# Forgetting attention on one Trainium2 core: the softmax denominator moves from the value product to GpSimd, and high and low values share one stationary tile

## The chip, the cores and the metric

The kernel runs on one core of one Trainium2 chip. The metric is the device time of one execution in microseconds (us), as the median of several runs. TensorE (PE) multiplies matrices, VectorE (DVE), ScalarE (ACT) and GpSimd (POOL) work element by element, and SyncE (SP) issues most of the transfers. PEld is TensorE's weight load.

## The reference, cut to what matters

One layer of a hybrid decoder: a prompt of 2048 tokens and eight sampled sequences of four tokens, each through differential attention (branch a) and forgetting attention (branch b), then gates and output projections. The change touches branch b on the prompt alone, with eight heads of 64 channels:

```python
def _forgetting_attn(q, k, v, F_q, F_k, q_pos, k_pos):
    s = jnp.einsum('bqhd,bkhd->bhqk', q, k, preferred_element_type=jnp.float32) * (DH_B ** -0.5)
    s = s + jnp.swapaxes(F_q, 1, 2)[..., :, None] - jnp.swapaxes(F_k, 1, 2)[..., None, :]
    s = jnp.where(q_pos[:, None] >= k_pos[None, :], s, NEG_INF)
    p = jax.nn.softmax(s, axis=-1)
    return jnp.einsum('bhqk,bkhd->bqhd', p.astype(v.dtype), v)
```

For every query the kernel needs two sums over the keys: of p times v, and of p alone (the denominator).

## The kernel before, in words

The program is a row of stages: projections, score maxima and gates, differential attention, forgetting attention (`attention_b`, from about 1855 to 2221 us), the sampled rows, and the merge. Accuracy is kept by splitting each float32 factor into a high part, rounded to the type of the fast matmul, and a low part, the remainder; a product then takes three matmuls (high by high, high by low, low by high).

`attention_b` walks through 160 steps. For each of eight heads (u) and four groups of 512 queries (g), a step takes two key tiles of 128 keys (kt and kt + 1). Scores stand with keys on partitions and queries along the columns. A full step is 2 x 512 = 1024 columns wide; the two steps on the diagonal of each group are 512 + 384 = 896 and 256 + 128 = 384 columns wide. A head has 12 full steps, four of 896 and four of 384, in all 17408 columns.

One step goes through four engines:

- TensorE: `scores(n)` makes the scores in PSUM with two matmuls per tile (L1996, L1997) and on the diagonal a mask product (L1999). It runs two steps ahead of the values (AHEAD).
- ScalarE: exp from PSUM into `pf` (L1943), which has four buffers (PR).
- VectorE: `cast(n)` copies `pf` into `p_hi` (L1955), then `low(n)` makes `p_lo = pf - p_hi` (L1960). Both read SBUF only and write SBUF.
- TensorE: three matmuls per tile into `acc` (L2030 to L2032). The stationary tile `v_hi` is 128 wide: 64 columns of values and 64 columns of ones, so rows 64 to 127 of `acc` receive the denominator; `p_hi` and `p_lo` both go through it. The third matmul multiplies the 64 columns of `v_lo` by `p_hi`.

At a group's end ScalarE copies `acc` to `o_t` (L1933), TensorE transposes it back in four pieces (`turn`, L2008), and VectorE divides (L1967, L1971). SyncE stores the result and loads the operands of a later head.

The order on each engine is written out by hand, and waits on semaphores tie them: `p_done` (exp is there), `split_done` (both parts are there), `pv_done` (the value product is done). GpSimd has one instruction in the whole stage, the fill of `ones` (L1924), which two ScalarE copies (L1937) carry into the two `v_hi` buffers before TensorE starts.

Of the kernel before, what the change touches and what calls it, by code (L numbers as in the profile page):

```python
# [24 lines left out]
P = 128  # L25
F32 = mybir.dt.float32
# [3 lines left out]
ALU = mybir.AluOpType  # L30
ACT = mybir.ActivationFunctionType
# [8 lines left out]
HA, HB, DH, DVA = 4, 8, 64, 128  # L40
# [3 lines left out]
TILES = SEQ // P  # L44
HALF = TILES // 2
GROUP = 4
# [68 lines left out]
def tools(k, ctx, tag):  # L115

    nc = k.nc

    def sb(name, shape, dt=F32):
        return ctx.enter_context(nc.sbuf_tensor(f"{tag}_{name}", shape, dt))  # L120

    def ps(name, shape, dt=F32):
        return ctx.enter_context(nc.psum_tensor(f"{tag}_{name}", shape, dt))

    def sem(name):
        k.sems.append(nc.alloc_semaphore(f"{tag}_{name}"))
        return k.sems[-1]

    return sb, ps, sem
# [1204 lines left out]
def load_b(k, sp, u):  # L1334

    a, s, n = k.att, u % 2, 2 * HA + u
    q_hi, q_lo, k_hi, k_lo = (ap.rearrange("a (b d) s -> (a b) d s", b=2)[n] for ap in (k.q_hi, k.q_lo, k.k_hi, k.k_lo))
    shift, bias = (ap.rearrange("c (u t) p -> u c (t p)", t=TILES)[n] for ap in (k.neg_max, k.bias_row))
    ones = k.pick_rows[0:2]
    q2, k2, qm, km = a.k2[s][:, 0, :], a.k2[s][:, 1, :], a.km[s][:, 0, :], a.km[s][:, 1, :]  # L1340
    for dst, src in ((q2[0:DH], q_hi), (q2[DH:P], q_lo), (k2[0:DH], k_hi), (k2[DH:P], k_hi),
                     (qm[0:DH], q_hi), (qm[DH:DH + 2], shift), (qm[DH + 2:DH + 4], ones),
                     (km[0:DH], k_lo), (km[DH + 2:DH + 4], bias)):
        sp.dma_start(dst.bitcast(F32), src).then_inc(a.b_in[s], 16)
    for dst, src in ((a.v_hi[s], k.v_hi), (a.v_lo[s], k.v_lo)):
        view = src.rearrange("(t p) c -> p t c", p=P)[:, :, W + u * DH:W + (u + 1) * DH]
        sp.dma_start(dst[:, :, 0:DH].bitcast(F32), view).then_inc(a.b_v_in[s], 16)


def load_q(k, sp, h, g, without_shift=False, shift_only=False):  # L1350
# [521 lines left out]
def attention_b(k):  # L1872


    nc, a = k.nc, k.att
    dv = DH
    o_out = k.o_b[0:SEQ].rearrange("(t p) c -> p t c", p=P)
    NGR = TILES // GROUP
    steps = [(u, g, kt) for u in range(HB) for g in range(NGR) for kt in range(0, 4 * g + 4, 2)]
    N, NS = len(steps), len(steps) // HB  # L1880
    AHEAD, PLACES, PR, HR, LATE, OR = 2, 3, 4, 4, 1, 8
    AUG = DH + 4
    tile_width = lambda g, kt: 512 - P * max(0, kt - 4 * g)
    width = lambda n: sum(tile_width(steps[n][1], steps[n][2] + j) for j in range(2))
    ends = [n for n in range(N) if n + 1 == N or steps[n + 1][1] != steps[n][1]]
    group_of = lambda n: steps[n][0] * NGR + steps[n][1]
    with ExitStack() as ctx:
        sb, ps, sem = tools(k, ctx, "att_b")
        ones = sb("ones", [P, TILES, DH])
        pf = sb("pf", [P, PR, 1024])  # L1890
        p_hi, p_lo = sb("p_hi", [P, HR, 1024], F32R), sb("p_lo", [P, HR, 1024], F32R)
        o_t = sb("o_t", [P, 2, 512])
# [1 line left out]
        o = sb("o", [P, OR, GROUP, dv])  # L1894
        s_ps = ps("s_ps", [P, PLACES, 1024])
        acc = ps("acc", [P, 2, 512])
        ones_made, ones_done, s_done, p_done, hi_done, split_done, pv_done = (
            sem(n) for n in ("ones_made", "ones_done", "s_done", "p_done", "hi_done", "split_done", "pv_done"))
        acc_read, turned_done, recip_done, o_done = (sem(n) for n in ("acc_read", "turned_done", "recip_done", "o_done"))
        stored = [sem(f"stored{i}") for i in range(OR)]  # L1900

        with nc.Block() as block:
# [18 lines left out]

            @block.gpsimd
            def _(pool):
                nc.gpsimd.memset(ones[:], 1.0).then_inc(ones_made, 1)  # L1924

            @block.scalar
            def _(act):
                def take(m):
                    G = group_of(m)
                    act.wait_ge(pv_done, m + 1)  # L1930
                    if G >= 2:
                        act.wait_ge(turned_done, G - 1)
                    nc.scalar.activation(o_t[:, G % 2, :], acc[:, G % 2, :], ACT.Copy).then_inc(acc_read, 1)  # L1933

                act.wait_ge(ones_made, 1)
                for s in range(2):
                    nc.scalar.activation(a.v_hi[s][:, :, dv:P], ones[:], ACT.Copy).then_inc(ones_done, 1)  # L1937
                for n in range(N):
                    w = width(n)
                    act.wait_ge(s_done, n + 1)  # L1940
                    if n >= PR:
                        act.wait_ge(split_done, n - PR + 1)
                    nc.scalar.activation(pf[:, n % PR, 0:w], s_ps[:, n % PLACES, 0:w], ACT.Exp).then_inc(p_done, 1)  # L1943
                    if n - LATE in ends:
                        take(n - LATE)
                take(N - 1)

            @block.vector
            def _(dve):
                def cast(n):  # L1950
                    w = width(n)
                    dve.wait_ge(p_done, n + 1)
                    if n >= HR:
                        dve.wait_ge(pv_done, n - HR + 1)
                    nc.vector.tensor_copy(p_hi[:, n % HR, 0:w], pf[:, n % PR, 0:w]).then_inc(hi_done, 1)  # L1955

                def low(n):
                    w = width(n)
                    dve.wait_ge(hi_done, n + 1)
                    nc.vector.tensor_tensor(p_lo[:, n % HR, 0:w], pf[:, n % PR, 0:w], p_hi[:, n % HR, 0:w].bitcast(F32),  # L1960
                                            ALU.subtract).then_inc(split_done, 1)

                def finish(m):
                    G = group_of(m)
                    view = acc[:, G % 2, :].rearrange("p (j c) -> p j c", j=GROUP)
                    dve.wait_ge(turned_done, G + 1)
                    nc.vector.reciprocal(recip[:, G % 2, :], view[:, :, dv]).then_inc(recip_done, 1)  # L1967
                    dve.wait_ge(recip_done, G + 1)
                    if G >= OR:
                        dve.wait_ge(stored[G % OR], 16 * (G // OR))  # L1970
                    nc.vector.tensor_tensor(o[:, G % OR, :, :], view[:, :, 0:dv],  # L1971
                                            recip[:, G % 2, :].unsqueeze(2).to_broadcast([P, GROUP, dv]), ALU.mult).then_inc(o_done, 1)

                for n in range(N):
                    cast(n)
                    low(n)
                    if n - LATE - 1 in ends:
                        finish(n - LATE - 1)
                finish(N - 1)

            @block.tensor
            def _(pe):
# [21 lines left out]
                def turn(m):  # L2004
                    G = group_of(m)
                    pe.wait_ge(acc_read, G + 1)
                    for j in range(GROUP):
                        last = nc.tensor.transpose(acc[:, G % 2, j * P:(j + 1) * P], o_t[:, G % 2, j * P:(j + 1) * P], k.ident[:])  # L2008
                    last.then_inc(turned_done, 1)

                pe.wait_ge(ones_done, 2)
                for n in range(AHEAD):
                    scores(n)
                for n, (u, g, kt) in enumerate(steps):
                    if n + AHEAD < N:
                        scores(n + AHEAD)
                    if n - LATE in ends:
                        turn(n - LATE)
                    s, G = u % 2, group_of(n)
                    if n % NS == 0:  # L2020
                        pe.wait_ge(a.b_v_in[s], 32 * (u // 2 + 1))
                    pe.wait_ge(split_done, n + 1)
                    if kt == 0 and G >= 2:
                        pe.wait_ge(o_done, G - 1)
                    at = 0
                    for j in range(2):
                        w = tile_width(g, kt + j)
                        hi, lo = p_hi[:, n % HR, at:at + w], p_lo[:, n % HR, at:at + w]
                        out = acc[:, G % 2, 512 - w:512]
                        nc.tensor.matmul(out, a.v_hi[s][:, kt + j, :], hi, start=kt + j == 0, stop=False, skip_group_check=True)  # L2030
                        nc.tensor.matmul(out, a.v_hi[s][:, kt + j, :], lo, start=False, stop=False, skip_group_check=True)
                        last = nc.tensor.matmul(acc[0:dv, G % 2, 512 - w:512], a.v_lo[s][:, kt + j, 0:dv], hi, start=False, stop=False,  # L2032
                                                skip_group_check=True)
                        at += w
                    last.then_inc(pv_done, 1)
                turn(N - 1)


# [713 lines left out]
```

## Time and profile before

| what | value |
|---|---|
| median of three runs | 2807.65 us (2806.07 to 2812.7) |
| profiled execution's own time | 2808.91 us |
| its span | 2807.3 us |
| TensorE busy | 2617.9 us, 93% |
| VectorE busy | 1546.4 us, 55% |
| ScalarE busy | 951.1 us, 34% |
| GpSimd busy | 186.0 us, 7% |
| GpSimd's work in the stage of the change | one memset of 0.95 us |

The busy time of a matmul holds its latency, so neighbouring matmuls overlap in the records: what one costs in a row of them is the distance from its start to the next one's start. Shares are averages over the span; what a change in one stage is worth is read inside that stage. A wait is named by its engine and by what ended it.

### The profile page before, as it was taken

Reading aid. Unit: us, or ns where it says so; the run is one execution under the profiler, and the core shown is the slowest. Engines: PE = TensorE matmul, PEld = TensorE weight load, DVE = VectorE, ACT = ScalarE, POOL = GpSimd, SP = SyncE. Lnnn points to the kernel's source line nnn. Section 1 sums busy time; section 2 is a strip of 40 time slices with the busy share of each in tenths; the row PEclk is TensorE's granted clock in tenths of the full one; section 3 lists DMA queues with packets and bytes.
Section 4 is the critical chain, followed back from the end, with each engine's and each line's share of the span. In section 5 each row is a group of like instructions: output and inputs, shape, how many; then the busy total and the mean of one; then the engine's idle time right before and its main releaser. Section 6 shows DMA issues by size and latency. Waiting matters only on the chain. (4 is left out here: it accounts for less than half of the span.)

```text
span 2807.3 us, 34615 instructions
## 1 busy us (share of the span) xinstructions
PE 2617.9 (93%) x12699; PEld 2005.5 (71%) x12699; DVE 1546.4 (55%) x2460; ACT 951.1 (34%) x1525; POOL 186.0 (7%) x182
## 2 busy tenths in 40 slices
PE   4999999995999989999999999989999786899998
PEld 1688888873777767777777677767777653788886
DVE  3322144645345546666777377767777545555553
ACT  3011112233222227774000477754444323222221
POOL 0000001220012210000000200000000000000000
PEclk9999999997999999999999999999999988999999
DMA  7454555543554276653444966435564396344331
GB/s 274 175 207 178 192 180 163 167 119 118 173 158 152 80 192 159 154 147 106 121 123 116 201 136 136 103 72 108 100 122 84 99 331 239 126 134 134 134 123 47
DMA packets 285790, 413.03 MB, mean 147 GB/s; under 512 B 77689, under 2 KB 169433, under 8 KB 276090
## 3 DMA queue, kind: packets, MB, share of 16 engines
q1 hardware_dynamic: 275190, 379.34, 47.3%
q10 hardware_dynamic: 9404, 31.73, 3.1%
q8 instruction: 84, 1.38, 0.2%
q0 software_dynamic: 1056, 0.13, 0.1%
q14 instruction: 56, 0.46, 0.1%
HBM read 273.60 MB, written 137.52 MB: 146 GB/s over the span
## 5 line engine op out<-in xcount | busy, mean ns | idle before, releaser
L1579 DVE TENSOR_REDUCE max_neg_top<-max_s_ps 128x1 f32<-128x1024 f32 (+7 forms) x384 | 349.1, 913 | 169.7 <-PE max_s_ps L1637 113.7
L740 PE MATMUL proj_z<-first_km,h_hi 128*128 128x512 f32 (+1 forms) x600 | 239.9, 400 | 0.0
L740 PE MATMUL proj_z<-first_km,h_lo 128*128 128x512 f32 (+1 forms) x600 | 236.5, 394 | 0.0
L740 PE MATMUL proj_z<-first_v,h_hi 128*128 128x512 f32 (+1 forms) x600 | 235.0, 392 | 0.0
L1943 ACT ACTIVATE att_b_pf<-att_b_s_ps 128x1024 f32<-128x1024 f32 (+2 forms) x160 | 141.0, 899 | 144.4 <-PE att_b_s_ps L1997 77.2
L1540 ACT ACTIVATE max_s_ps<-max_s_ps,max_neg_top 128x128 f32<-128x128 f32 (+2 forms) x192 | 161.0, 838 | 72.5 <-DVE max_neg_top L1579 72.0
L1960 DVE TENSOR_TENSOR att_b_p_lo<-att_b_pf,att_b_p_hi 128x1024 fp32r<-128x1024 f32 (+2 forms) x160 | 170.5, 1065 | 5.5
L740 PE MATMUL proj_z<-proj_w_hi,h_hi 128*128 128x512 f32 x384 | 151.2, 394 | 0.0
L740 PE MATMUL proj_z<-proj_w_hi,h_lo 128*128 128x512 f32 x384 | 149.8, 390 | 0.0
L740 PE MATMUL proj_z<-proj_w_lo,h_hi 128*128 128x512 f32 x384 | 149.6, 389 | 0.0
L1782 DVE SCALAR_TENSOR_TENSOR att_a_pc<-att_a_pf,keep_neg_lam 128x512 f32<-128x512 f32 (+3 forms) x160 | 107.0, 669 | 74.9 <-ACT att_a_pf L1765 74.5
L989 POOL TENSOR_TENSOR proj_rstd<-proj_rstd,keep_neg_half 128x8 f32<-128x8 f32 (+1 forms) x68 | 112.4, 1653 | 472.7 <-DVE proj_rstd L1195 472.7
L1115 ACT ACTIVATE proj_z_sb<-proj_z 128x512 f32<-128x512 f32 (+1 forms) x68 | 40.6, 597 | 302.3 <-PE proj_z L740 302.3
L1955 DVE CAST att_b_p_hi<-att_b_pf 128x1024 fp32r<-128x1024 f32 (+2 forms) x160 | 97.5, 610 | 80.9 <-ACT att_b_pf L1943 80.7
L740 PEld LDWEIGHTS proj_z<-first_km,h_lo 128*128 128x128 f32 (+1 forms) x600 | 111.2, 185 | 28.4
L740 PEld LDWEIGHTS proj_z<-first_v,h_hi 128*128 128x128 f32 (+1 forms) x600 | 111.3, 185 | 26.3
L740 PEld LDWEIGHTS proj_z<-first_km,h_hi 128*128 128x128 f32 (+1 forms) x600 | 111.4, 186 | 24.5
L1632 PE MATMUL max_s_ps<-map_k,map_q 128*128 128x512 f32 (+2 forms) x320 | 117.8, 368 | 11.8 <-ACT max_s_ps L1540 11.8
L1534 ACT ACTIVATE max_out<-max_z 128x512 f32<-128x512 f32 (+1 forms) x54 | 32.0, 593 | 267.4 <-PE max_z L1661 255.8
L1193 DVE TENSOR_REDUCE proj_ss<-proj_sq 128x8 f32<-128x512 f32 (+1 forms) x68 | 46.6, 685 | 126.2 <-ACT proj_sq L1116 126.2
L740 PE MATMUL mrg_ps_y<-wo_hi,mrg_uT_hi 128*128 128x512 f32 (+1 forms) x272 | 109.4, 402 | 3.1 <-DVE mrg_uT_lo L2601 2.5
L740 PE MATMUL mrg_ps_o<-mrg_w_hi,mrg_yT_hi 128*128 128x512 f32 (+1 forms) x272 | 109.6, 403 | 2.4 <-DVE mrg_yT_lo L2601 2.4
(404 smaller groups left out, 6294.6 us busy)
## 6 DMA issues: line engine op xcount, KB each, us to landing
w_raw<-in_w_in SPq DMA_DIRECT2D x144, 256.0 KB, 4.8
mrg_mix<-scratch_mixes SPq DMA_DIRECT2D x16, 1024.0 KB, 4.8
map_qm<-scratch_q_hi SPq DMA_DIRECT2D x48, 256.0 KB
map_k<-scratch_k_hi SPq DMA_DIRECT2D x37, 256.0 KB
head_w<-in_w_ada SPq DMA_DIRECT2D x8, 1024.0 KB, 6.8
scratch_mixes<-proj_out SPq DMA_DIRECT2D x32, 256.0 KB
scratch_v_hi<-proj_v_hi SPq DMA_DIRECT2D x32, 256.0 KB, 2.1
scratch_v_lo<-proj_v_lo SPq DMA_DIRECT2D x32, 256.0 KB, 2.4
```

What stands on the lines that cost most here:

```text
L740: ins = nc.tensor.matmul(out, left(*lt), right(*rt), start=first and n == 0, stop=last and n == len(terms) - 1)
L989: nc.gpsimd.tensor_tensor(rstd[0:pn, :], rstd[0:pn, :], k.neg_half[0:pn, :], ALU.pow).then_inc(rstd_done, 1)
L1115: nc.scalar.activation(z_sb[0:pn, n % 2, :], src, ACT.Copy)
L1193: step.inc(nc.vector.reduce_sum(ss[0:pn, :], si.rearrange("p (u d) -> p u d", d=DH), AX.X))
L1534: nc.scalar.activation(out[0:pn, n % R, :], z[0:pn, n % 2, :], ACT.Copy).then_inc(z_read, 1)
L1540: nc.scalar.activation(s, s, ACT.Exp, bias=neg_top[:, kh, u, qt:qt + 1], accum_out=sums[:, kh, u, qt:qt + 1]).then_inc(sum_done, 1)
L1579: nc.vector.tensor_reduce(neg_top[:, kh, u, qt:qt + 1], s_ps[:, x % SLOTS, 0:width[x]], AX.X, ALU.max, negate=True).then_inc(max_done, 1)
L1632: nc.tensor.matmul(o, q2, k2, start=True, stop=False)
L1782: nc.vector.scalar_tensor_tensor(pc[:, n % CR, 0:w], pf[:, n % PR, 1, 0:w], k.neg_lam[:], pf[:, n % PR, 0, 0:w], ALU.mult, ALU.add).then_i ...
L1943: nc.scalar.activation(pf[:, n % PR, 0:w], s_ps[:, n % PLACES, 0:w], ACT.Exp).then_inc(p_done, 1)
L1955: nc.vector.tensor_copy(p_hi[:, n % HR, 0:w], pf[:, n % PR, 0:w]).then_inc(hi_done, 1)
L1960: nc.vector.tensor_tensor(p_lo[:, n % HR, 0:w], pf[:, n % PR, 0:w], p_hi[:, n % HR, 0:w].bitcast(F32), ALU.subtract).then_inc(split_done, 1)
```

## The change

- The upper 64 columns of the stationary tile hold the low values in place of ones. One matmul with `p_hi` then gives high by high in rows 0 to 63 of `acc` and low by high in rows 64 to 127; a second one, 64 wide, adds high values by `p_lo`. Two matmuls per tile stand where three stood.
- The denominator is summed on GpSimd: each `pf` tile is added to `sums` (1024 columns), and at a group's end the two halves are added into `total` (512 columns). ScalarE may overwrite a `pf` buffer only when GpSimd has read it as well.
- `turn` uses plain matmuls: against `pair` (two identities added, which joins rows 0 to 63 with rows 64 to 127), and against a column of ones for the denominator. It comes one step later in TensorE's order.
- The output ring `OR` has four places in place of eight; the fill of ones and its copies are gone.

```diff
-    for dst, src in ((a.v_hi[s], k.v_hi), (a.v_lo[s], k.v_lo)):
+    for dst, src in ((a.v_hi[s][:, :, 0:DH], k.v_hi), (a.v_hi[s][:, :, DH:P], k.v_lo)):
...
-    AHEAD, PLACES, PR, HR, LATE, OR = 2, 3, 4, 4, 1, 8
+    AHEAD, PLACES, PR, HR, LATE, OR = 2, 3, 4, 4, 1, 4
...
-                nc.gpsimd.memset(ones[:], 1.0).then_inc(ones_made, 1)
+                g_ = nc.gpsimd
+                g_.memset(ones[:], 1.0).then_inc(filled, 1)
+                flat = sums[:].rearrange("p j q -> p (j q)")
+                for n, (u, g, kt) in enumerate(steps):
+                    G, p = group_of(n), pf[:, n % PR, :]
+                    if g and kt == 0:
+                        continue
+                    pool.wait_ge(p_done, n + 1)
+                    if g and kt == 2:
+                        pool.wait_ge(total_done, G)
+                        g_.tensor_tensor(flat, pf[:, (n - 1) % PR, :], p, ALU.add).then_inc(added, 2)
+                    elif kt < 4 * g:
+                        pool.wait_ge(added, n)
+                        g_.tensor_tensor(flat, flat, p, ALU.add).then_inc(added, 1)
+                    else:
+                        if kt == 0:
+                            pool.wait_ge(total_done, G)
+                            g_.memset(flat, 0.0).then_inc(zeroed, 1)
+                            pool.wait_ge(zeroed, u + 1)
+                        else:
+                            pool.wait_ge(added, n)
+                        at = 0
+                        for j in range(2):
+                            w = tile_width(g, kt + j)
+                            last = g_.tensor_tensor(sums[:, j, 512 - w:512], sums[:, j, 512 - w:512], p[:, at:at + w], ALU.add)
+                            at += w
+                        last.then_inc(added, 1)
+                    if n in ends:
+                        pool.wait_ge(added, n + 1)
+                        if G >= 2:
+                            pool.wait_ge(turned_done, G - 1)
+                        g_.tensor_tensor(total[:, G % 2, :], sums[:, 0, :], sums[:, 1, :], ALU.add).then_inc(total_done, 1)
...
                     if n >= PR:
                         act.wait_ge(split_done, n - PR + 1)
+                        act.wait_ge(added, n - PR + 1)
...
+                nc.vector.tensor_tensor(pair[:], k.ident[:, 0:dv], k.ident[:, dv:P], ALU.add).then_inc(pair_made, 1)
...
                     for j in range(GROUP):
-                        last = nc.tensor.transpose(acc[:, G % 2, j * P:(j + 1) * P], o_t[:, G % 2, j * P:(j + 1) * P], k.ident[:])
+                        nc.tensor.matmul(acc[:, G % 2, j * P:j * P + dv], o_t[:, G % 2, j * P:(j + 1) * P], pair[:], start=True, stop=True)
+                    pe.wait_ge(total_done, G + 1)
+                    for j in range(GROUP):
+                        last = nc.tensor.matmul(acc[:, G % 2, j * P + dv:j * P + dv + 1], total[:, G % 2, j * P:(j + 1) * P], ones[:],
+                                                start=True, stop=True)
                     last.then_inc(turned_done, 1)
...
-                    if n - LATE in ends:
-                        turn(n - LATE)
+                    if n - LATE - 1 in ends:
+                        turn(n - LATE - 1)
...
-                        nc.tensor.matmul(out, a.v_hi[s][:, kt + j, :], lo, start=False, stop=False, skip_group_check=True)
-                        last = nc.tensor.matmul(acc[0:dv, G % 2, 512 - w:512], a.v_lo[s][:, kt + j, 0:dv], hi, start=False, stop=False,
+                        last = nc.tensor.matmul(acc[0:dv, G % 2, 512 - w:512], a.v_hi[s][:, kt + j, 0:dv], lo, start=False, stop=False,
                                                 skip_group_check=True)
```

GpSimd's instructions in the stage before, the second row of the fence being the only one that is work:

```order
L1922 UNCONDITIONAL_BRANCH
L1924 MEMSET att_b_ones 128x1024
L1902 UNCONDITIONAL_BRANCH
```

And in the changed kernel, for the first three of the 32 groups (`att_b_sums` is the running sum, `att_b_total` the group's total, `att_b_pf` the probabilities):

```order
L1928 MEMSET att_b_ones 128x1
L1944 MEMSET att_b_sums 128x1024
L1951 TENSOR_TENSOR att_b_sums<-att_b_sums,att_b_pf 128x512
L1951 TENSOR_TENSOR att_b_sums<-att_b_sums,att_b_pf 128x384
L1951 TENSOR_TENSOR att_b_sums<-att_b_sums,att_b_pf 128x256
L1951 TENSOR_TENSOR att_b_sums<-att_b_sums,att_b_pf 128x128
L1958 TENSOR_TENSOR att_b_total<-att_b_sums 128x512
L1937 TENSOR_TENSOR att_b_sums<-att_b_pf 128x1024
...
L1937 TENSOR_TENSOR att_b_sums<-att_b_pf 128x1024
L1940 TENSOR_TENSOR att_b_sums<-att_b_sums,att_b_pf 128x1024 x2
```

GpSimd goes from one instruction to a queue through the whole stage: per head 9 additions of 1024 columns, four each of 512, 384, 256 and 128, four of 512 for the totals, and one memset.

TensorE at the first group's end before, where `acc` of the group is turned (L2008) and the next group's value products follow:

```order
L1996 MATMUL att_b_s_ps<-map_k_0 128x384
L1997 MATMUL att_b_s_ps<-first_km 128x384
L1999 MATMUL att_b_s_ps<-keep_mask_q,keep_ident_b 128x128
L2008 MATMUL att_b_acc<-keep_ident,att_b_o_t 128x128 x4
L2030 MATMUL att_b_acc<-att_b_p_hi,first_v 128x512
L2031 MATMUL att_b_acc<-att_b_p_lo,first_v 128x512
L2032 MATMUL att_b_acc<-att_b_p_hi,first_v 64x512
```

The same group's turn in the changed kernel:

```order
L2029 MATMUL att_b_s_ps<-map_k_0 128x128
L2030 MATMUL att_b_s_ps<-first_km 128x128
L2032 MATMUL att_b_s_ps<-keep_mask_q,keep_ident_b 128x128
L2043 MATMUL att_b_acc<-att_b_pair,att_b_o_t 128x64 x4
L2046 MATMUL att_b_acc<-att_b_ones,att_b_total 128x1 x4
L2069 MATMUL att_b_acc<-att_b_p_hi,first_v 128x512
L2070 MATMUL att_b_acc<-att_b_p_lo,first_v 64x512
```

The turn stands behind one more step of scores and values, it has eight small matmuls in place of four transposes, and each tile's value product has two matmuls in place of three.

## Rows read from the trace of the kernel before

**Rows 1.** The page's head and its row of TensorE (busy us, share, instructions):

```profile
span 2807.3 us, 34615 instructions
PE 2617.9 (93%) x12699; PEld 2005.5 (71%) x12699; DVE 1546.4 (55%) x2460; ACT 951.1 (34%) x1525; POOL 186.0 (7%) x182
```

**Rows 2.** Busy time by stretch; last three columns: TensorE clock, DMA share, GB/s:

```profile
1855.50:2221.00 365.50, 360.08 (x1856) 276.80 (x1856) 277.33 (x384) 158.94 (x194) 0.95 (x1) 0.99 0.46 93
...
2132.00:2177.00 45.00, 44.92 (x238) 34.72 (x237) 34.91 (x49) 19.96 (x26) 0.00 (x0) 1.00 0.52 107
```

**Rows 3.** Waits from 1860 to 2219 us: total us, times, longest us:

```profile
DVE att_b_p_hi L1955 <- ACT att_b_pf L1943: 80.7, 64, 9.1
...
PEld att_b_acc L2030 <- DVE att_b_p_lo L1960: 8.0, 32, 0.3
```

**Rows 4.** Timeline, start of the stage: start us, duration us, engine, line:

```profile
1855.55 0.95 POOL L1924 MEMSET att_b_ones<- 128x1024 f32 x1 [231.15 <-POOLq L1699]
...
1858.58 0.79 PE L1996 MATMUL att_b_s_ps<-map_k 128*128 128x512 f32 x1 [6.58 <-ACT head_v_hi L1937]
```

**Rows 5.** Timeline of TensorE near the stage's end:

```profile
2211.16 0.40 PE L2032 MATMUL att_b_acc<-att_b_p_hi,head_v_lo 128*64 128x512 f32 x1
2211.39 0.39 PE L2030 MATMUL att_b_acc<-att_b_p_hi,head_v_hi 128*128 128x512 f32 x1
...
2218.35 0.22 PE L2032 MATMUL att_b_acc<-att_b_p_hi,head_v_lo 128*64 128x128 f32 x1
...
2219.26 0.66 PE L2008 MATMUL att_b_acc<-keep_ident,att_b_o_t 128*128 128x128 f32 x4 [0.69 <-ACT att_b_o_t L1933]
```

**Rows 6.** The page's groups of VectorE's two operations on each step:

```profile
L1960 DVE TENSOR_TENSOR att_b_p_lo<-att_b_pf,att_b_p_hi 128x1024 fp32r<-128x1024 f32 (+2 forms) x160 | 170.5, 1065 | 5.5
L1955 DVE CAST att_b_p_hi<-att_b_pf 128x1024 fp32r<-128x1024 f32 (+2 forms) x160 | 97.5, 610 | 80.9 <-ACT att_b_pf L1943 80.7
```

**Rows 7.** The same two operations by shape, the widest (busy us, mean ns):

```profile
L1960 DVE TENSOR_TENSOR att_b_p_lo<-att_b_pf,att_b_p_hi 128x1024 fp32r<-128x1024 f32 x96 | 117.6, 1225 | 3.3
L1955 DVE CAST att_b_p_hi<-att_b_pf 128x1024 fp32r<-128x1024 f32 x96 | 66.2, 690 | 49.9 <-ACT att_b_pf L1943 49.7
```

**Rows 8.** Timeline: four plain float32 matmuls of the next stage:

```profile
2224.44 1.03 PE L2354 MATMUL smp_ps_x<-keep_ident,keep_lf 128*64 128x128 f32 x4 [4.52 <-PEq L134]
```

**Rows 9.** Groups of GpSimd by line and shape (busy us, mean ns, idle us before):

```profile
L989 POOL TENSOR_TENSOR proj_rstd<-proj_rstd,keep_neg_half 128x8 f32<-128x8 f32 x64 | 105.9, 1655 | 455.4 <-DVE proj_rstd L1195 455.4
...
L279 POOL TENSOR_TENSOR head_rstd<-head_rstd,keep_neg_half 128x4 f32<-128x4 f32 x2 | 2.0, 1019 | 16.5 <-DVE head_rstd L328 16.5
L481 POOL TENSOR_SCALAR_AFFINE_SELECT side_tile<-side_tile 128x512 f32<-128x512 f32 x1 | 1.7, 1704 | 0.1
...
L1924 POOL MEMSET att_b_ones<- 128x1024 f32 x1 | 1.0, 951 | 231.1 <-POOLq L1699 231.1
...
L258 POOL MEMSET head_bias<- 128x512 f32 x1 | 0.5, 528 | 0.0
```

**Rows 10.** One line of GpSimd in the merge stage: min/median/max ns:

```profile
L2510 POOL TENSOR_TENSOR mrg_rstd<-mrg_ms,keep_neg_half x17: 1032/2068/2082, 2367.2 to 2744.9; 128x4 f32<-128x4 f32 x16, 32x4 f32<-32x4 f32 x1
```

**Rows 11.** Timeline of VectorE and GpSimd, around L2510 twice:

```profile
2367.19 1.03 POOL L2510 TENSOR_TENSOR mrg_rstd<-mrg_ms,keep_neg_half 128x4 f32<-128x4 f32 x1 [141.66 <-DVE mrg_ms L2584]
...
2368.50 1.23 DVE L2586 TENSOR_TENSOR mrg_gates<-mrg_gates,mrg_y 128x1024 f32<-128x1024 f32 x1 [1.40 <-ACT mrg_y L2525]
...
2577.89 1.23 DVE L2586 TENSOR_TENSOR mrg_gates<-mrg_gates,mrg_y 128x1024 f32<-128x1024 f32 x1
2577.91 2.07 POOL L2510 TENSOR_TENSOR mrg_rstd<-mrg_ms,keep_neg_half 128x4 f32<-128x4 f32 x1 [21.77 <-DVE mrg_ms L2584]
```

**Rows 12.** Timeline of VectorE and GpSimd, around L989 and L604:

```profile
637.78 2.73 DVE L604 TENSOR_SCALAR w_raw<-w_raw,early_rstd 128x1024 f32<-128x1024 f32 x4
637.95 2.60 POOL L989 TENSOR_TENSOR proj_rstd<-proj_rstd,keep_neg_half 128x8 f32<-128x8 f32 x1 [4.30 <-DVE proj_rstd L1195]
```

**Rows 13.** Busy time by stretch, one in which TensorE is often idle:

```profile
640.00:690.00 50.00, 23.68 (x108) 15.12 (x109) 30.23 (x57) 21.44 (x33) 2.65 (x7) 0.69 0.41 127
```

More of the change, by code:

```diff
@@ L1344, in load_b @@
         sp.dma_start(dst.bitcast(F32), src).then_inc(a.b_in[s], 16)
-    for dst, src in ((a.v_hi[s], k.v_hi), (a.v_lo[s], k.v_lo)):
+    for dst, src in ((a.v_hi[s][:, :, 0:DH], k.v_hi), (a.v_hi[s][:, :, DH:P], k.v_lo)):
         view = src.rearrange("(t p) c -> p t c", p=P)[:, :, W + u * DH:W + (u + 1) * DH]
-        sp.dma_start(dst[:, :, 0:DH].bitcast(F32), view).then_inc(a.b_v_in[s], 16)
+        sp.dma_start(dst.bitcast(F32), view).then_inc(a.b_v_in[s], 16)
 def load_q(k, sp, h, g, without_shift=False, shift_only=False):
@@ L1888, in attention_b @@
         sb, ps, sem = tools(k, ctx, "att_b")
-        ones = sb("ones", [P, TILES, DH])
+        ones = sb("ones", [P, 1])
+        sums, total = sb("sums", [P, 2, 512]), sb("total", [P, 2, 512])
+        pair = sb("pair", [P, dv])
         pf = sb("pf", [P, PR, 1024])
@@ L1896, in attention_b @@
         acc = ps("acc", [P, 2, 512])
-        ones_made, ones_done, s_done, p_done, hi_done, split_done, pv_done = (
-            sem(n) for n in ("ones_made", "ones_done", "s_done", "p_done", "hi_done", "split_done", "pv_done"))
+        filled, zeroed, added, total_done, pair_made, s_done, p_done, hi_done, split_done, pv_done = (
+            sem(n) for n in ("filled", "zeroed", "added", "total_done", "pair_made", "s_done", "p_done", "hi_done", "split_done", "pv_done"))
         acc_read, turned_done, recip_done, o_done = (sem(n) for n in ("acc_read", "turned_done", "recip_done", "o_done"))
@@ L1933, in take @@
                     nc.scalar.activation(o_t[:, G % 2, :], acc[:, G % 2, :], ACT.Copy).then_inc(acc_read, 1)
-                act.wait_ge(ones_made, 1)
-                for s in range(2):
-                    nc.scalar.activation(a.v_hi[s][:, :, dv:P], ones[:], ACT.Copy).then_inc(ones_done, 1)
                 for n in range(N):
@@ L2006, in turn @@
                     pe.wait_ge(acc_read, G + 1)
+                    if G == 0:
+                        pe.wait_ge(pair_made, 1)
                     for j in range(GROUP):
-                        last = nc.tensor.transpose(acc[:, G % 2, j * P:(j + 1) * P], o_t[:, G % 2, j * P:(j + 1) * P], k.ident[:])
+                        nc.tensor.matmul(acc[:, G % 2, j * P:j * P + dv], o_t[:, G % 2, j * P:(j + 1) * P], pair[:], start=True, stop=True)
[3 more added lines that the diff above has]
+                                                start=True, stop=True)
                     last.then_inc(turned_done, 1)
-                pe.wait_ge(ones_done, 2)
+                pe.wait_ge(filled, 1)
                 for n in range(AHEAD):
```

## The prediction, made before the changed kernel ran

> **What bounds the kernel now.** I read the page's head first: span 2807.3 us, TensorE busy 93% of it [rows 1]. That share is an average, so the stretches come next. In the stage of the change TensorE is busy 360.1 of 365.5 us, and in a 45 us stretch inside it 44.9 us, with the clock at its full level (granted 1.00) [rows 2]. VectorE is busy 34.9 us of such a stretch, ScalarE 20.0, GpSimd not at all. The waits say the same: VectorE waited 80.7 us for exp, while TensorE's weight load waited 8.0 us in 32 pieces for `p_lo` [rows 3]. So the stage is bound by TensorE, with slack on VectorE of about 10 us in 45. The first scores start at 1858.58 us and the last value product ends at 2218.57 us [rows 4, 5]: 360.0 us for eight heads, 45.0 us each. The next stage starts after the last turn, so what the stage gains or loses reaches the span in full.
>
> **TensorE's part.** The third value product goes. Its records read 0.40 us for 512 columns, but the next matmul starts 0.23 us after it [rows 5], and that distance is the price. A head has 17408 columns, or 34 times 512: 34 x 0.23 = 7.8 us per head. The turn grows: four transposes take 0.66 us [rows 5]; now four plain products and four of one column follow. Four plain float32 products took 1.03 us [rows 8], so the eight cost between nothing more and 2 x 1.03 - 0.66 = 1.4 us more per group; I take 0.25 us, 1 us per head, since one column is little work. TensorE then needs 45.0 - 7.8 + 1 = 38.2 us per head, from 37.2 to 42.8. If nothing else were near, that is a gain of 54 us (18 to 62).
>
> **GpSimd's part.** Per head the order shows 29 additions with 9 x 1024 + 4 x (512 + 384 + 256 + 128) + 4 x 512 = 16384 columns, and a memset of 1024. The trace has no wide addition on GpSimd; the nearest rows are in [rows 9]. A memset of 1024 columns takes 951 ns and one of 512 takes 528: 0.83 ns per column, 0.10 us fixed. A small two-input operation takes 1019 ns on 4 columns and 1655 on 8, so its fixed part is 1.019 - 4 x 0.159 = 0.38 us (the 0.159 per column is the power, not the read). An addition reads two tensors; at a column of one tensor in 0.83 ns that is 1.65 ns per column. So an addition of 1024 columns takes 0.38 + 1.69 = 2.07 us, and a head 29 x 0.38 + 16384 x 0.00165 + 0.95 = 11.0 + 27.1 + 0.95 = 39.1 us. The low end is the memset's price for all: 29 x 0.10 + 13.6 + 0.95 = 17.4 us. The high end is the rate of the dearest wide row, 1704 ns for 512 columns or 3.33 ns per column: 11.0 + 54.5 + 0.95 = 66.5 us. I take 39.1, between them, since it is built from the fixed part of a two-input row and the stream of a wide one. The Trainium skill (GPSIMD Engine Reference, § 3.1 Elementwise, side-by-side cycle accounting) gives 4497 ns for an addition of 2048 float32 columns, by which a head would be an estimated 37 us and the time about 3010; no row here shows a wide addition.
>
> **Do the two engines run side by side?** This decides the sign. VectorE spends 170.5 us on `low` and 97.5 us on `cast` [rows 6], 268 us or 33.5 us per head; both read only SBUF. Rows of before show such operations holding GpSimd up. L2510 on 4 columns took 1.03 us at 2367.19, with VectorE's two-input L2586 starting only at 2368.50; the same line took 2.07 us at 2577.91, 0.02 us behind the start of the same L2586, which lasts 1.23 us [rows 11]. The median of its 17 runs is 2068 ns against a minimum of 1032 [rows 10]. L989 took 2.60 us beside four one-input operations L604 from SBUF to SBUF, which are of `cast`'s kind, against a mean of 1655 [rows 9, 12]. The one-sided delay is about the rest of VectorE's instruction, and VectorE's own L2586 kept its 1.23 us. What a long read of GpSimd does to VectorE no row shows: the small power has nothing to read after its first columns. From both sides: it costs nothing, or VectorE waits for the whole addition. I take the whole, because L2510 behaves as if whole instructions take turns. The Trainium skill (SBUF, State Buffer, § Who interferes with whom) says that VectorE and GpSimd share a pair of ports as an exclusive lock for a whole instruction, for a cast in a two-port mode and for an operation with two SBUF inputs against a reading one of GpSimd. Of that rule the trace agrees on the one side (2.07 us against 1.03); its other side is the forecast below.
>
> With turns, a head needs VectorE's 33.5 us and GpSimd's 39.1 us one after the other: 72.6 us, above TensorE's 38.2. Even GpSimd's low end gives 33.5 + 17.4 = 50.9 us, more than the 45.0 of now. If the fixed 11.0 us of the additions lie beside VectorE's work, it is 61.6 us. The division (L1967, L1971) reads PSUM and can run beside GpSimd. A full step then takes 0.69 + 1.23 + 2.07, 4.0 us, the first two from [rows 7].
>
> **What hides and what does not.** ScalarE now waits for GpSimd as well before it writes a fourth `pf` buffer on; behind that wait stand the later exps and the group's copy, and TensorE's scores wait for those. This is how GpSimd's pace reaches TensorE. The later turn costs nothing: `acc` has two halves. The ring of four outputs costs nothing either, since a store has a whole head's time to land. The transfers keep their number and size. TensorE will be idle for half of each step, and the clock may fall to its lower level: in a stretch where TensorE was busy 47% the granted clock averaged 0.69 [rows 13]. At the lower level, half the rate, a matmul would take 0.46 us, the eight of a step 3.7 us, still under 4.0; I count zero, and up to 1 us a head in the range. The start gains: TensorE waited until 1858.58 us for the fill of ones that began at 1855.55 [rows 4]; a one-column fill ends about 0.4 us after that, a gain of 2.6 us. The end loses the last addition and the longer turn, 2.0 us.
>
> **The sum.** 8 x (72.6 - 45.0) = +220.8; start -2.6; end +2.0; together +220.2. Against the profiled execution: span 2807.3 + 220.2 = 3027.5 us, and 1.6 us around it (own time 2808.9) gives 3029.1. That execution is 1.3 us above the median of the runs, 2807.65; so the median after is 3027.8, rounded to 3028 us.
>
> **The rivals.**
>
> - *No turns while GpSimd reads long* (faster). The additions run beside VectorE, and GpSimd (39.1), TensorE (38.2) and VectorE (34.9) are all close to 39 us per head; the engines cannot all be packed, so I take 41. 8 x (41 - 45.0) = -32, less 0.6 at the ends: 2775 us. For it: VectorE's operations kept their times beside GpSimd in every row read. Against it: GpSimd's did not [rows 10 to 12]. Chance 0.13.
> - *Only the cast takes turns*. The two-input `low` shares with the additions. 12.2 + 39.1 = 51.3 us per head: 8 x 6.3 - 0.6 = +50, 2858 us. Against it stands L2510, which was held by a two-input operation. Chance 0.10.
> - *Turns, and dear additions*. At 3.33 ns per column a head takes 33.5 + 66.5 = 100 us: +439, 3247 us. For it is the only wide row that reads on GpSimd [rows 9]; but it does more per column than an addition. Chance 0.07.
> - *The gain of TensorE arrives in full* (38.2 us per head, 2753 us) would need GpSimd under 38 us and no turns. It lies within the first rival's 0.13.
>
> **How the numbers follow.** The forecast, turns with additions of the middle price, has 0.70. Its own range goes from 61.6 us per head (+132, 2940) to 84 us (additions at 2.3 ns per column, +311, 3119). Two in ten outside: I go down to take in the second rival, 2850, and up to 3120. Below lies the first rival, above the third. A difference under 0.3%, 8 us, could hardly be told from none; it needs some 44 to 46 us per head, which only the way between the first two rivals passes through: 0.03. Faster: 0.12. Slower: 0.85.
>
> **What would show it.** In the changed kernel's profile: additions on GpSimd of 1024 columns near 2.1 us when nothing is in their way and longer in the mean; `cast` and `low` longer than 690 and 1225 ns or idle before them without another cause; VectorE and GpSimd together adding up to nearly the stage; TensorE busy near half of it and waiting for `p_lo`; about 4 us from one full step to the next. The forecast is wrong if VectorE's operations keep their lengths and pace beside GpSimd: then the stage is at 41 us per head. If the additions alone take over 3 us undisturbed, the price was wrong and not the turns.

## The result, and the profile after

The changed kernel is slower: 3013.93 us median of four runs (3010.27 to 3016.41) against 2810.18 us for the kernel before; the ratio is 1.0723, 95% interval 1.0707 to 1.0739. The forecast was 3028 us. The profiled execution has a span of 3014.8 us, 207.5 us above the 2807.3 of before [rows 1].

The page's head and its engine row, which answer to [rows 1]:

```profile
span 3014.8 us, 35151 instructions
...
PE 2714.3 (90%) x12763; PEld 2065.9 (69%) x12763; DVE 1783.6 (59%) x2461; ACT 949.1 (31%) x1523; POOL 611.5 (20%) x422
```

ScalarE did what it did before. VectorE is busy 237 us longer with one instruction more, and TensorE's share of the span fell.

Busy time by stretch in the changed kernel (length, PE, PEld, DVE, ACT, POOL, then granted TensorE clock, DMA share, GB/s), to be held against [rows 2]:

```profile
1855.50:2430.00 574.50, 452.31 (x1920) 334.71 (x1920) 514.52 (x385) 156.71 (x192) 426.54 (x241) 0.78 0.30 60
...
2100.00:2150.00 50.00, 38.41 (x162) 27.41 (x160) 45.80 (x33) 13.43 (x17) 37.72 (x23) 0.80 0.16 35
```

The whole loss lies in this stage. VectorE is busy 45.8 of 50 us and GpSimd 37.7, so by busy time both ran at once for most of it. That is what the next rows correct. TensorE's clock fell from 0.99 to 0.78.

VectorE's and GpSimd's operations by shape (busy us, mean ns), to be held against [rows 6, 7]:

```profile
L1992 DVE TENSOR_TENSOR att_b_p_lo<-att_b_pf,att_b_p_hi 128x1024 fp32r<-128x1024 f32 x96 | 208.9, 2176 | 3.3
L1987 DVE CAST att_b_p_hi<-att_b_pf 128x1024 fp32r<-128x1024 f32 x96 | 145.5, 1516 | 24.4 <-ACT att_b_pf L1975 24.4
L1940 POOL TENSOR_TENSOR att_b_sums<-att_b_sums,att_b_pf 128x1024 f32<-128x1024 f32 x48 | 142.0, 2959 | 25.2 <-ACT att_b_pf L1975 19.4
```

The same subtraction on the same shape takes 2176 ns in place of 1225, the same cast 1516 in place of 690. Their count, 96 each, is the old one.

Where that time goes is seen in the timeline. VectorE's and GpSimd's rows in a stretch of five microseconds (start us, duration us):

```profile
2201.42 1.23 DVE L1992 TENSOR_TENSOR att_b_p_lo<-att_b_pf,att_b_p_hi 128x1024 fp32r<-128x1024 f32 x1
...
2201.72 3.16 POOL L1940 TENSOR_TENSOR att_b_sums<-att_b_sums,att_b_pf 128x1024 f32<-128x1024 f32 x1 [2.75 <-ACT att_b_pf L1975]
...
2202.56 2.88 DVE L1987 CAST att_b_p_hi<-att_b_pf 128x1024 fp32r<-128x1024 f32 x1
...
2205.47 2.19 DVE L1992 TENSOR_TENSOR att_b_p_lo<-att_b_pf,att_b_p_hi 128x1024 fp32r<-128x1024 f32 x1
```

The subtraction ends at 2202.65. The addition on GpSimd had started at 2201.72 and ends at 2204.88, 2.23 us behind the subtraction's end. The cast is recorded from 2202.56 on and ends at 2205.44, 0.56 us behind the addition's end; alone it takes 0.69. Each waits inside its own record for the other engine's whole instruction. So busy time here holds waiting, and the sum of both engines' busy times exceeds the stage.

The whole stage shows the same. In it 49 casts and 56 subtractions of 1024 columns start while an addition is running; they end 0.55 to 0.56 us and 1.08 to 1.09 us behind that addition's end, though their own records last between 0.94 and 3.32 us. Where the addition starts second (21 casts, 16 subtractions), they keep their 0.69 and 1.23 us. If the two engines only shared a rate, both would be slower at once; here the first keeps its time and the second waits. The division, which reads PSUM, keeps its time beside GpSimd (425 ns before):

```profile
L2003 DVE TENSOR_TENSOR att_b_o<-att_b_acc,att_b_recip 128x256 f32<-128x256 f32 x32 | 13.6, 424 | 1.1
```

Waits in the stage (total us, times, longest us), against [rows 3]:

```profile
PEld att_b_acc L2069 <- DVE att_b_p_lo L1992: 133.8, 91, 4.4
PE att_b_acc L2069 <- DVE att_b_p_lo L1992: 109.7, 77, 4.0
...
DVE att_b_recip L1999 <- PE att_b_acc L2046: 17.8, 12, 4.0
...
ACT att_b_pf L1975 <- POOL att_b_sums L1940: 3.6, 1, 3.6
```

TensorE waits for `p_lo`, 133.8 us at its weight load in place of 8.0. A wait is put down to the engine that came last, and for ScalarE that was GpSimd only once: this speaks against the new semaphore wait for the sums as the path of the loss, and load_full below, which has no such wait, settles it.

### The profile page after: what moved, and what is told of

It is laid out like the page before. It is cut to its first block and busy times, and to the rows that moved or that the text cites. A ratio compares the mean times of both kernels' runs of the same rounds, so it can differ in the third digit from the quotient of the medians.

```text
span 3014.8 us, 35151 instructions
## 1 busy us (share of the span) xinstructions
PE 2714.3 (90%) x12763; PEld 2065.9 (69%) x12763; DVE 1783.6 (59%) x2461; ACT 949.1 (31%) x1523; POOL 611.5 (20%) x422
## 5 line engine op out<-in xcount | busy, mean ns | idle before, releaser
L1992 DVE TENSOR_TENSOR att_b_p_lo<-att_b_pf,att_b_p_hi 128x1024 fp32r<-128x1024 f32 (+2 forms) x160 | 295.4, 1846 | 5.5
L1987 DVE CAST att_b_p_hi<-att_b_pf 128x1024 fp32r<-128x1024 f32 (+2 forms) x160 | 211.6, 1323 | 27.5 <-ACT att_b_pf L1975 27.5
L989 POOL TENSOR_TENSOR proj_rstd<-proj_rstd,keep_neg_half 128x8 f32<-128x8 f32 (+1 forms) x68 | 112.4, 1653 | 473.2 <-DVE proj_rstd L1195 473.2
L1951 POOL TENSOR_TENSOR att_b_sums<-att_b_sums,att_b_pf 128x512 f32<-128x512 f32 (+3 forms) x128 | 161.8, 1283 | 24.4 <-ACT att_b_pf L1975 17.7
L1940 POOL TENSOR_TENSOR att_b_sums<-att_b_sums,att_b_pf 128x1024 f32<-128x1024 f32 x48 | 142.0, 2959 | 25.2 <-ACT att_b_pf L1975 19.4
L2069 PE MATMUL att_b_acc<-att_b_p_hi,head_v_hi 128*128 128x512 f32 (+3 forms) x160 | 78.0, 491 | 60.4 <-DVE att_b_p_lo L1992 55.3
L2548 POOL TENSOR_TENSOR mrg_rstd<-mrg_ms,keep_neg_half 128x4 f32<-128x4 f32 (+1 forms) x17 | 34.0, 1998 | 485.3 <-DVE mrg_ms L2622 485.3
L2069 PE MATMUL att_b_acc<-att_b_p_hi,first_v 128*128 128x512 f32 (+3 forms) x160 | 77.7, 490 | 57.8 <-DVE att_b_p_lo L1992 54.4
```

The costliest lines, as they stand in the source:

```text
L989: nc.gpsimd.tensor_tensor(rstd[0:pn, :], rstd[0:pn, :], k.neg_half[0:pn, :], ALU.pow).then_inc(rstd_done, 1)
L1940: g_.tensor_tensor(flat, flat, p, ALU.add).then_inc(added, 1)
L1951: last = g_.tensor_tensor(sums[:, j, 512 - w:512], sums[:, j, 512 - w:512], p[:, at:at + w], ALU.add)
```

## The experiments

Two theories were open. By the first, whole instructions of VectorE and GpSimd take turns, and the stage is their sum. By the rival the loss comes from what else changed: the longer turn, the clock, the order and the waits for the sums. Each ratio below is to runs of the kernel before that were taken together with it; their medians lie between 2809.1 and 2811.4 us.

**A side load alone (load_full).** The kernel before, with the output ring at four places and the loop below on GpSimd. `run` is a buffer that only GpSimd uses, `own` is the tile of ones, which nobody else uses after the stage's start:

```diff
+                for n, (u, g, kt) in enumerate(steps):
+                    pool.wait_ge(p_done, n + 1)
+                    ws = [1024] if kt < 4 * g else [tile_width(g, kt), tile_width(g, kt + 1)]
+                    if g and kt == 0:
+                        ws = []
+                    if n in ends:
+                        ws.append(512)
+                    for w in ws:
+                        g_.tensor_tensor(run[:, 0:w], run[:, 0:w], own[:, 0:w], ALU.add).then_inc(side, 1)
+                        m += 1
+                        pool.wait_ge(side, m)
```

> The kernel before with a side load: GpSimd runs additions of the same shapes and at the same pace as the changed kernel (29 per head, 16384 columns), on buffers of its own, and nothing waits for a result of them. TensorE, ScalarE and the buffers are as before (the output ring has 4 places). Theory (whole instructions of VectorE and GpSimd take turns): VectorE needs its 33.5 us per head plus GpSimd's 36 to 39, so some 70 us per head against 45, about 2990 to 3020 us in all. Rival (the loss comes from TensorE's new turn, its lower clock and the added waits for GpSimd's sums): no change, 2810 us within 0.3%.

Measured: 3009.61 us (3005.8 to 3014.63), ratio 1.0715 (1.0695 to 1.0736). Neither TensorE's work nor any wait of another engine differs from the kernel before, and practically the whole loss is there (stage of 558.6 us against 567.0). VectorE's rows of this kernel:

```profile
L1979 DVE TENSOR_TENSOR att_b_p_lo<-att_b_pf,att_b_p_hi 128x1024 fp32r<-128x1024 f32 x96 | 209.4, 2181 | 3.3
L1974 DVE CAST att_b_p_hi<-att_b_pf 128x1024 fp32r<-128x1024 f32 x96 | 150.8, 1571 | 32.1 <-ACT att_b_pf L1962 32.0
```

They are the changed kernel's, within 4%, though GpSimd reads other buffers. So the data are not what they meet on. The rival falls as the cause of the loss.

**Half of the load (load_half).** Each `w` above is halved (`w = w // 2`).

> As load_full with each side addition half as wide (8192 columns per head, still 29 additions). Theory: a head needs 33.5 us of VectorE plus 8192 x 1.9 ns + 29 x 0.3 us = 24 us of GpSimd, 57.7 us if the fixed parts count in full and 49 if they lie beside VectorE's work: 2840 to 2910 us. If the loss were a fixed price per collision and not the length of the instruction, the time would be near that of load_full. Rival (nothing of it is the ports): 2810 us.

Measured: 2869.79 us (2867.83 to 2871.24), ratio 1.0213 (1.0196 to 1.0230). That is 60 us over before, some 52.5 us per head: between the 49 and the 57.7 of the expectation, nearer to the case in which the fixed parts of GpSimd's instructions lie beside VectorE's work. What an addition adds behind the VectorE instruction that it met (median over the changed kernel's stage) is 2.22 us at 1024 columns, 1.13 at 512 and 0.31 at 128, so 2.13 ns per column and 0.04 us fixed; by this a head here needs 33.5 + 8192 x 0.00213 + 29 x 0.04 = 52.1 us. The price goes by the length of the instruction; halving the width took off more than half of the loss, since TensorE's 45 us per head cover the first part.

**Writes in place of reads (load_write).** Each addition becomes two memsets, with the same waits:

```diff
-                        g_.tensor_tensor(run[:, 0:w], run[:, 0:w], own[:, 0:w], ALU.add).then_inc(side, 1)
-                        m += 1
-                        pool.wait_ge(side, m)
+                        for _ in range(2):
+                            g_.memset(run[:, 0:w], 0.0).then_inc(side, 1)
+                            m += 1
+                            pool.wait_ge(side, m)
```

> As load_full with each side addition replaced by two memsets of the same width, about as long together (2 x 0.95 us for 1024 columns), which write and read nothing. If turns are taken over any work of GpSimd: near load_full, 2950 to 3020 us. If they are over reads in the two-input subtraction, and over both directions only in the cast: VectorE's subtraction keeps its 1225 ns, the cast is held for up to 0.95 us, 45 to 54 us per head, 2810 to 2880 us.

Measured: 2819.60 us (2817.45 to 2822.47), ratio 1.0034 (1.0016 to 1.0051). The rows by shape:

```profile
L1941 POOL MEMSET att_b_run<- 128x1024 f32 x144 | 169.6, 1178 | 23.6 <-ACT att_b_pf L1963 16.3
L1980 DVE TENSOR_TENSOR att_b_p_lo<-att_b_pf,att_b_p_hi 128x1024 fp32r<-128x1024 f32 x96 | 117.7, 1226 | 3.3
L1975 DVE CAST att_b_p_hi<-att_b_pf 128x1024 fp32r<-128x1024 f32 x96 | 90.1, 939 | 36.5 <-ACT att_b_pf L1963 36.5
```

The subtraction keeps its length to the nanosecond (1226 against 1225), the cast goes from 690 to 939, and the memset from 951 to 1178. So it is not GpSimd's being busy that costs. A memset reads nothing, so what the subtraction meets in load_full, as far as these two kinds of GpSimd instruction tell, is the reads; the cast is held by writes as well. The Trainium skill (SBUF — State Buffer, § Who interferes with whom) says that a VectorE instruction with two SBUF inputs contends with a GpSimd instruction that reads SBUF and not with one that only writes it, and that VectorE in a two-port mode, which a cast can enter, contends with GpSimd. These rows agree.

**The cast on ScalarE (cast_act).** The changed kernel with `p_hi` written by ScalarE:

```diff
+                    act.wait_ge(p_done, n + 1)
+                    if n >= HR:
+                        act.wait_ge(pv_done, n - HR + 1)
+                    nc.scalar.activation(p_hi[:, n % HR, 0:w], pf[:, n % PR, 0:w], ACT.Copy).then_inc(hi_done, 1)
...
-                    cast(n)
                     low(n)
```

> The changed kernel with one edit: p_hi is written by ScalarE (a copy right behind each exp) in place of VectorE, so VectorE has only the subtraction on each step. Theory (turns of whole instructions): the profile of the changed kernel gives 70.9 us per head with 12.2 us of casts in it; without them 58.7 us, so 8 x 12.2 = 98 us less than 3014: about 2916 us, 2890 to 2950. If only the two-port cast took turns and the subtraction did not, the stage would fall to GpSimd's own pace, 40 to 45 us per head, near 2790. If what costs is GpSimd's pace or the waits for it alone, nothing changes: 3014 us.

Measured: 2918.09 us (2916.99 to 2919.36), ratio 1.0375 (1.0358 to 1.0392), 96 us under the changed kernel against the 98 of the sum. Taking 12.2 us per head of one party out of the queue takes 12.0 out of the stage: the two engines' times add. That the fit is this close is in part luck, as the stage also holds time in which neither of the two has a record, and it fell from 33.7 to 15.8 us.

**What TensorE's gain is worth without the sums (no_sums).** The changed kernel without GpSimd's additions (their loop, ScalarE's wait for `added` and TensorE's for `total_done` go; `total` is filled once):

> The changed kernel with GpSimd's additions left out: the denominators come from a constant tile, the two-matmul product, the new turn and the later place of the turn stay, ScalarE does not wait for GpSimd. Theory: TensorE binds again at 45.0 - 7.8 us per head plus the new turn, which at 16 records in the profile looks nearer 2 us per group than my 0.9: 41 to 45 us per head, 2775 to 2810 us, VectorE at its old durations. Rival (turn, clock and order are what costs): it stays near 3010 us.

Measured: 2823.36 us (2820.12 to 2827.74), ratio 1.0046 (1.0029 to 1.0063). A surprise: with GpSimd idle and a third of the value products gone, it is no faster than before. My 2775 to 2810 missed. No engine is full in it; a stretch at the full clock, then the wait on VectorE that tells why (the clock was 0.89 in two of six stretches and 1.00 in the others):

```profile
1990.00:2035.00 45.00, 42.29 (x239) 32.53 (x237) 33.79 (x49) 18.88 (x23) 0.00 (x0) 1.00 0.54 107
...
DVE att_b_recip L1969 <- PE att_b_acc L2015: 56.1, 30, 4.7
```

and the timeline of a turn on TensorE:

```profile
1942.18 1.00 PE L2013 MATMUL att_b_acc<-att_b_pair,att_b_o_t 128*128 128x64 f32 x8
...
1943.02 1.00 PE L2015 MATMUL att_b_acc<-att_b_ones,att_b_total 128*128 128x1 f32 x8
1943.88 0.47 PE L2038 MATMUL att_b_acc<-att_b_p_hi,head_v_hi 128*128 128x512 f32 x1
```

The turn takes 1.70 us, from 1942.18 to 1943.88: each plain float32 matmul stands as two records, and four with a single column cost 0.86 us from start to start, where four with 64 cost 0.84. The change put the turn one step later on TensorE and left the division where it was on VectorE. VectorE then stood at the division with the next cast and subtraction behind it.

**The division later, or the turn early again (no_sums_late_finish, no_sums_early_turn).** Two ways to set the order right, both on no_sums:

```diff
-                    if n - LATE - 1 in ends:
-                        finish(n - LATE - 1)
+                    if n - LATE - 2 in ends:
+                        finish(n - LATE - 2)
```

```diff
-                    if n - LATE - 1 in ends:
-                        turn(n - LATE - 1)
+                    if n - LATE in ends:
+                        turn(n - LATE)
```

> no_sums with one edit: VectorE's division of a group stands one step later in its order, as TensorE's turn does. In the profile of no_sums VectorE waited 56.1 us for turned values before it (30 waits, up to 4.7 us), with cast and low queued behind; the kernel before had 3.1 us of this. Theory A (the later turn without a later division is what ate TensorE's gain): the wait goes, TensorE binds at 45.0 - 7.8 + 4 x 1.2 = 42 us per head, about 2785 us. Theory B (the length of the new turn and the clock ate it): it stays within 8 us of 2823.

> no_sums with one edit: the turn stands where the kernel before had it, one step after the group's end. Theory A (order): the same gain as with the later division, about 2785 us, perhaps some us above it since TensorE waits for ScalarE's copy (0.7 us in 32 places at most). Theory B (length of the turn and clock): within 8 us of 2823.

Measured: 2787.48 us (ratio 0.9912, 0.9896 to 0.9929) and 2782.50 us (0.9897, 0.9880 to 0.9914). Both confirm the order: it cost 36 and 41 us there. TensorE is full again with the later division:

```profile
1945.00:1990.00 45.00, 44.98 (x261) 35.26 (x259) 36.69 (x51) 21.43 (x27) 0.00 (x0) 1.00 0.52 107
```

So in these kernels the product with high and low values in one tile is worth 1.0% at most, even with denominators for nothing: of the 7.8 us per head saved, some 5 go to the longer turn (4 x 1.34, worked out below).

**The order in the changed kernel itself (late_finish).** The same later division, with GpSimd's sums in place:

> The changed kernel with the division of a group one step later in VectorE's order, the edit that gave no_sums 36 us. In the changed kernel VectorE waited 23.2 us in 13 places for turned values, against 60.8 us in 32 in no_sums. Theory (VectorE's and GpSimd's instructions in turn are the bound, and GpSimd goes on working while VectorE waits there): little comes back, 0 to 12 us, 3002 to 3014 us. Rival (order is a loss of its own on top of the turns): the 36 us come back here as well, 2978 us.

Measured: 3002.39 us (2998.65 to 3005.07), ratio 1.0676 (1.0655 to 1.0696). It gives back 12 us, not 36. That fits the expectation that GpSimd goes on while VectorE stands there, so that most of the wait is paid already; no run takes this apart.

**The sums on VectorE (dve_sums).** GpSimd idle; VectorE adds, ScalarE casts, the division is later:

```diff
+                    elif kt < 4 * g:
+                        dve.wait_ge(added, n)
+                        v.tensor_tensor(flat, flat, p, ALU.add).then_inc(added, 1)
...
                     low(n)
+                    add(n)
```

> The changed kernel with the sums on VectorE in place of GpSimd (same additions, the first step of a head as two copies), the cast on ScalarE and the division one step later; GpSimd is idle. If the sharing is what makes GpSimd's help dear, VectorE alone does the same work faster: 21.3 us of subtractions, about 20 us of additions and 3 us of divisions are 44 us per head, TensorE 42, ScalarE 38: 44 to 47 us per head, 2790 to 2830 us, against 3014 with GpSimd. If not, it cannot be under 2916.

Measured: 2819.34 us (2816.95 to 2824.92), ratio 1.0030 (1.0020 to 1.0039). VectorE does all of GpSimd's additions and the stage is 99 us shorter than with the help of GpSimd (cast_act), though its division is also one step later. That edit gave 12 us in the changed kernel; in cast_act VectorE stood 35.7 us at the division, so it may have been worth more there. Even the 36 us that it gave without sums would leave over 60 us. Its additions of 1024 columns:

```profile
L1983 DVE TENSOR_TENSOR att_b_sums<-att_b_sums,att_b_pf 128x1024 f32<-128x1024 f32 x48 | 58.5, 1219 | 0.0
```

1.22 us, against the 2.22 that GpSimd's add behind VectorE's: where the two take turns, GpSimd's addition takes more of VectorE's time than VectorE's own.

**Two edits of order on it (dve_sums_take, dve_sums_take_add).** No engine was full in dve_sums. ScalarE's copy of a finished group was put behind the exp of two steps later:

```diff
+                    if n - 2 in ends:
+                        take(n - 2)
...
-                    if n - LATE in ends:
-                        take(n - LATE)
```

> dve_sums with one edit: ScalarE's copy of a finished group (take) stands after the exp of two steps later and before that step's cast, a step later than in dve_sums, where it waited 23.8 us for the last value product while the next exp and cast stood behind it, and VectorE 41.6 us for p_hi. No engine is full in dve_sums (TensorE 42.3, VectorE 39.9, ScalarE 36.3 us of 45), so the loss is in such waits. Expected: half of it comes back, 10 to 20 us, 2800 to 2810 us, level with the kernel before. If the stage is bound by something else: 2819 us.

and then each addition behind the next subtraction:

```diff
                     low(n)
-                    add(n)
+                    if n:
+                        add(n - 1)
```

> dve_sums_take with a second edit: VectorE adds step n - 1 to the sums after the subtraction of step n, so that no addition stands ahead of a subtraction that TensorE waits for. Expected: TensorE's 34.3 us of waits for p_lo go for the most part, 5 to 15 us better than dve_sums_take: 2785 to 2805 us, the floor being no_sums_late_finish with 2787, whose denominators cost nothing. If it gives nothing, 2800 to 2810 us.

Measured: 2811.78 us (ratio 1.0007, 0.9997 to 1.0016) and 2811.69 us (1.0007, 0.9997 to 1.0017). The first edit gave back 8 us, a little less than the 10 to 20 expected, the second nothing, which misses my 2785 to 2805: TensorE still waited 22.8 us at its weight load for `p_lo`, against 24.5 without it (the 34.3 us of the expectation were those of dve_sums). A stretch of dve_sums_take:

```profile
1990.00:2035.00 45.00, 42.98 (x242) 33.16 (x241) 41.10 (x59) 36.68 (x45) 0.00 (x0) 1.00 0.55 107
```

TensorE is busy 43.0, VectorE 41.1 and ScalarE 36.7 of 45 us, so none is full, and which wait keeps the stage there was not shown. The time is level with the kernel before, and no version tried with right denominators beats it.

## Why the prediction was right, and where its steps were off

- **The bound before, and the price of a matmul**: held. The stage went from 360.0 us to 567.0 (first scores at 1858.34, last value product to 2425.31 us), and the rest of the span moved by less than 1 us.
- **Whole instructions in turn**: held, and was the sign. It was taken from one side only (GpSimd behind VectorE, [rows 10 to 12]); the timeline of after, load_full and cast_act showed the other. Predicted 72.6 us per head, measured 567.0 / 8 = 70.9. From the cast of one full step to the cast of the next it took 4.0 us (median), as forecast.
- **GpSimd's price**: 39.1 us per head predicted. With the measured 2.13 ns per column and 0.04 us fixed behind VectorE it is 34.9 + 1.2 + 0.95 = 37.0. The total came near by luck: 1.65 ns per column was too low (27.1 in place of 34.9 us), and 0.38 us counted in full for each of 29 additions was too high (11.0 in place of 1.2). With nothing of VectorE in its way an addition of 1024 columns takes 2.35 to 2.39 us (15 of them in cast_act), not 2.07.
- **Time in which neither works**: the sum had none. In 33.7 us of the 567.0, 4.2 per head, neither VectorE nor GpSimd has a record, and the divisions come on top. The seams make up for much of it: an instruction that waited ends 0.14 us sooner behind the other than it takes alone (0.55 against 0.69, 1.08 against 1.23). So 33.5 + 37.0 lies close to 70.9 because what was left out on either side nearly cancels.
- **The turn on TensorE**: this term was mis-sized, and its row was misread. L2354 in [rows 8] are four transposes, at a granted clock of 0.50, and not plain float32 matmuls. A transpose stands as one record, a plain float32 matmul as two, as the same stage showed before:

```profile
L2357 PE MATMUL smp_ps_pn<-smp_const,keep_logf x2: 215/225/235, 2230.1 to 2230.2; 32*8 32x32 f32 x2
```

  I took 0.25 us more per group. The new turn takes 1.70 us up to the next matmul's start; before, the four transposes took 0.36:

```profile
2042.70 0.60 PE L2008 MATMUL att_b_acc<-keep_ident,att_b_o_t 128*128 128x128 f32 x4
...
2043.06 0.48 PE L2030 MATMUL att_b_acc<-att_b_p_hi,first_v 128*128 128x512 f32 x1
```

  The excess is 1.34 us, 5.4 per head in place of 1, near the upper bound of 1.4. It changed nothing while VectorE and GpSimd were the bound, but TensorE needs 41.7 us per head (stage of no_sums_early_turn, 333.7 us) and not 38.2, and the gain of 54 us that I gave it was 29 at best (2811.4 before beside it, 2782.5).
- **"The later turn costs nothing"**: wrong. I looked at the halves of `acc` and not at who waits for the turned values. VectorE's division does, with the next cast behind it: 12 us in the changed kernel, 36 to 41 without the sums.
- **No turns while GpSimd reads long, 2775 us**: fell. Had it held, the order and the turn would have kept the time above 2775 anyway, as no_sums with 2823 shows.
- **The clock**: counted at zero. It fell to 0.78 in the stage, and TensorE was busy 79% of it, not half, since its matmuls ran slower in their records. In load_full it was 0.90 to 0.93 in three stretches, with nearly the same time for the kernel; so it cost little.
- **The ends**: TensorE's wait before the first scores went from 6.58 to 3.73 us, 2.9 in place of 2.6; but the stage began 2.6 us later (fill of ones at 1858.15 and not 1855.55), which the change does not explain. From the last value product's end to the last reciprocal it is 4.3 us in place of 1.4, so 2.9 and not 2.0.
- **The range**: its upper end of 84 us per head is 83.1 by its own terms. Nothing hangs on it.

The sum of the parts was 220.2 us, the spans differ by 207.5. The 1.7 us per head are 13.8 of the difference of 12.7; the two ends and the untouched stages together give back the other 1.1.

## What to carry to other kernels

Before moving element-wise work that reads SBUF to an idle GpSimd, add its price to VectorE's time spent in casts and in operations with two inputs in SBUF; if the sum exceeds the present bound, as 70.5 did 45.0 here, expect a loss, and see whether VectorE alone does it sooner. In a profile such sharing shows as longer records, not as waits: compare the mean duration of an unchanged operation on an unchanged shape. When one engine's step is put later, follow the value to its reader and move the reader too.

## What the runs showed of the hardware that was not expected

- A plain float32 matmul stands as two records and a transpose as one: four transposes of 128 x 128 took 0.36 us from the first start to the next matmul's (before), four matmuls by 64 columns 0.84 (no_sums).
- GpSimd's memsets hold up a cast (690 to 939 ns) and leave a two-input subtraction alone (1225 to 1226 ns), in load_write.
- A plain float32 matmul of 128 x 128 by one column takes as long as one by 64 columns: eight records of either in 1.00 us, in no_sums.
- Additions on buffers that no other engine uses meanwhile cost as much as those on shared ones: 3009.6 and 3013.9 us.
